# Final stage of a decoder step: unbroken second-row gathers, roots in three batches, six tiles summed by TensorE, a new tile order

## The chip, the core and the metric

The program runs on one core of one Trainium2 chip. The metric is the device time of one execution in microseconds (us). Before the change it is 1023.88 us, the median of three runs (1023.15, 1023.88 and 1028.37 us). The engines are called TensorE (PE in the profile, its weight loads PEld), VectorE (DVE), ScalarE (ACT), GpSimd (POOL) and SyncE (SP); a name with a q behind it is that engine's sequencer.

## The reference, cut to what matters

The whole program is one inference step of a one-layer decoder: an input projection, differential attention beside a short convolution, an output projection, and a mixture of 32 experts of which each token uses two. Only the end of it is touched by the change. It computes, in float32:

```python
def rmsnorm(x, g):
    y = xf * lax.rsqrt(jnp.mean(xf * xf, axis=-1, keepdims=True) + EPS)
    return y * g
...
    y = h + hier_moe(rmsnorm(h, norm_ffn), ...)   # two experts a token, each with a weight
...
    y_prompt = rmsnorm(xp, norm_final)[:, N_META:]
    y_sample = rmsnorm(xs, norm_final)
```

There are 1048 tokens (16 meta, 1024 prompt, 8 sample) of 1024 numbers each.

## The kernel before, in words

The tokens lie in NT = 9 tiles, one token a partition: tiles 0 to 7 have 128 rows, tile 8 has 24 (16 prompt rows and the 8 sample rows). The experts run over blocks of 96 token slots and store each block's output rows in a DRAM tensor, `expert_rows` (`y_dram` in the code). When the last block is stored, each token has two rows there, and the final stage makes h + w1 * row1 + w2 * row2 and normalises it. It works in these steps, tile by tile:

- **First rows.** POOL gathers row1 of each tile into `f_a` (L2245) while the last expert blocks run, all experts of these rows being stored by then, and SP loads h into `f_h` (L2241). DVE makes `f_a` = h + w1 * row1 (`first_sum`, L2266).
- **Second rows.** After the last block is stored, SP increments `s_ally` (L2064). POOL (`pool_f`, L2297) waits for it and gathers row2 of each tile into `f_b` (L2313), one indirect DMA a tile, 512 KB each (96 KB for tile 8).
- **Sum.** For the five tiles 0, 3, 6, 7 and 8, DVE makes `f_b` = w2 * row2 + `f_a` (L2362). For the four tiles of `BY_PE` = [1, 2, 4, 5], PE makes the sum in PSUM: the identity times `f_a` (L2375), then a diagonal matrix of the w2, made by DVE at L2273, times `f_b` (L2381). Each such tile fills a pair of PSUM banks with 2 x 512 columns, and there are four pairs in `f_bank`, so each pair is used once. The profile shows each of these fp32 multiplications as two records.
- **Squares.** ACT squares each tile and sums it along the row into `fsq`, in one instruction for a tile of DVE's (L2338) and in two halves for a tile of PE's (L2332). An extra ACTIVATION_READ_ACCUMULATOR record belongs to each.
- **Roots.** POOL's `root(i)` adds the two halves where PE made the tile (L2305), scales and adds EPS (L2307), and takes the power -0.5 (L2309), all on one column of `fsq`, each waiting for the one before it.
- **Norm.** DVE's `norm(i)` multiplies the sum by the root and by the gain into `f_h` (L2356; L2351 in two halves, out of PSUM, for a tile of PE's) and increments `s_fn`.
- **Output.** SP waits for `s_fn` to reach n + 1 and writes the tile out (L2282, L2284; tile 8 with two DMAs, L2286 and L2287).

The order of all this is written out by hand. Every engine goes through tiles 0 to 8. POOL's queue is the one that mixes two kinds of work: with LR = 4, gather i is followed by root i - 4, so gathers 0 to 4 go out in a row, then root 0, gather 5, root 1, gather 6, root 2, gather 7, root 3, gather 8, and roots 4 to 8:

```python
            for i in range(NT):
                ...
                if i >= LR:
                    root(i - LR)
            for i in range(NT - LR, NT):
                root(i)
```

DVE makes the sum of tile i (where it is DVE's) and then the norm of tile i - 2, so it is two tiles behind. ACT goes through the squares in order of the tiles, each one waiting for the one before it.

Of the kernel before, what the change touches and what calls it, by code (L numbers as in the profile page):

```python
# [39 lines left out]
NT = -(-TOK // P)  # L40
ROWS = [min(P, TOK - P * i) for i in range(NT)]
# [72 lines left out]
def step_kernel(nc, I, O):  # L114
# [15 lines left out]
    with ctx:  # L130
# [3 lines left out]
        def at(name, shape, dt, offset):  # L134
            return nc.alloc_sbuf_tensor_at(name, shape, dt, offset=offset)
# [20 lines left out]
        def C(name, rows=P):  # L156
            a, n = CAT[name]
            return cst[0:rows, a:a + n]
# [22 lines left out]
        gate_w = keep("gate_w", [P, 2, NT])  # L181
# [12 lines left out]
        r0 = region(200192)  # L194
# [103 lines left out]
        s_zero = sem("s_zero")  # L298
# [3 lines left out]
        s_pool = sem("s_pool")  # L302
# [257 lines left out]
        def store_tile(sp, i):  # L560
            M = ROWS[i]
            sp.wait_ge(s_hx, 2 * i + 2)
# [1306 lines left out]
        s_yst = [sem("s_yst0"), sem("s_yst1")]  # L1869
        s_ally = sem("s_ally")  # L1870
# [309 lines left out]
        def pe_m(pe):  # L2180
# [18 lines left out]
            def lists(pe):  # L2199
# [7 lines left out]
        f_h = [at(f"f_h{i}", [P, D], F32, r0 + 83456 + 4096 * i if i < 6 else r0 + 4096 * (i - 6)) for i in range(NT)]  # L2207
        f_a = [at(f"f_a{i}", [P, D], F32, (r_sc + 4096 * i + 128 * (i // 2)) if i < 3 else (r0 + 4096 * i) if i < 6 else o_s2 + 4096 * (i - 6))
               for i in range(NT)]
        f_b = [at(f"f_b{i}", [P, D], F32, r_o + 4096 * i if i < 6 else o_s2 + 4096 * (i - 3)) for i in range(NT)]  # L2210
        g_fin = at("g_fin", [P, D], F32, r0 + 49152)
        f_diag = at("f_diag", [P, NT, P], F32, r0 + 49152 + 4096)
        fsq = at("fsq", [P, NT, 4], F32, r0 + 49152 + 8704)
        s_fh = s_k4 + s_v4[0:1]
        FH0 = 16 * DEC * PAGES // 2
        s_fa = s_xg[0:3]
# [1 line left out]
        s_fy = [sem(f"s_fy{i}") for i in range(NT)]  # L2218
# [2 lines left out]
        s_fagain2, FS0 = s_rstd, NT  # L2221
        LR = 4
        s_fs = sem("s_fs")
        s_fdiag, FD0 = s_zero, 1
        s_fsum, FB0 = s_bias, 3
        s_fpe, FP0 = s_xn, NT
        BY_PE = [1, 2, 4, 5]
        f_bank = [(pj[0], pj[1]), (pj[3], pj[2]), (pj[4], pj[5]), (tp[0], tp[1])]
        s_fq = sem("s_fq")
        s_fr = sem("s_fr")  # L2230
        s_fn = sem("s_fn")
# [36 lines left out]

        def diagonals(dve):
            dve.wait_ge(s_more, 2)  # L2270
            for i in BY_PE:
                M = ROWS[i]
                dve.tensor_scalar(f_diag[0:M, i, :], C("ident", M), gate_w[0:M, 1, i:i + 1], None, ALU.mult).then_inc(s_fdiag, 1)  # L2273

        def sp_f(sp):

            def out(i):
                sp.wait_ge(s_fn, i + 1)
                r, o = i % RF, f_h[i]
                y = O["y_prompt"][0]  # L2280
                if i == 0:
                    sp.dma_start(y[0:P - META], o[META:P, :]).then_inc(s_fout[r], 16)  # L2282
                elif i < NT - 1:
                    sp.dma_start(y[P * i - META:P * (i + 1) - META], o[:]).then_inc(s_fout[r], 16)  # L2284
                else:
                    sp.dma_start(y[P * i - META:SEQ], o[0:TAIL, :]).then_inc(s_fout[r], 16)  # L2286
                    sp.dma_start(O["y_sample"].rearrange("b t d -> (b t) d"), o[TAIL:TAIL + DEC, :]).then_inc(s_fout[r], 16)  # L2287

            for i in range(NT):
                out(i)  # L2290
            for r in range(RF):
                tiles = len(range(r, NT, RF))
                sp.wait_ge(s_fout[r], FO0 + 16 * (tiles + (r == (NT - 1) % RF)))
            for s, v in ((s_kout, 48 * H), (s_vout, 48 * H), (s_cout, 48)):
                sp.wait_ge(s, v)

        def pool_f(pool, did):  # L2297
            pool.wait_ge(s_ally, 1)
            pool.wait_ge(s_more, 2)

            def root(i):
                M = ROWS[i]
                pool.wait_ge(s_fq, SQ[i])
                if i in BY_PE:
                    did(pool.tensor_tensor(fsq[0:M, i, 0:1], fsq[0:M, i, 0:1], fsq[0:M, i, 3:4], ALU.add))  # L2305
                    pool.wait_ge(s_pool, did.n[0])
                did(pool.tensor_scalar(fsq[0:M, i, 1:2], fsq[0:M, i, 0:1], 1.0 / D, EPS, ALU.mult, ALU.add))  # L2307
                pool.wait_ge(s_pool, did.n[0])
                pool.tensor_tensor(fsq[0:M, i, 2:3], fsq[0:M, i, 1:2], C("mhalf", M)[:, 0:1], ALU.pow).then_inc(s_fr, 1)  # L2309
# [10 lines left out]
        SQ = [i + 1 + sum(j <= i for j in BY_PE) for i in range(NT)]  # L2320

        def act_f(act):
            act.wait_ge(s_ally, 1)
            for i in range(NT):
                M = ROWS[i]
                if i >= 1:
                    act.wait_ge(s_fq, SQ[i - 1])
                if i in BY_PE:
                    n = BY_PE.index(i)
                    act.wait_ge(s_fpe, FP0 + n + 1)  # L2330
                    for b in range(2):
                        act.activation(f_a[i][0:M, 512 * b:512 * (b + 1)], f_bank[n][b][0:M, :], ACT.Square,  # L2332
                                       accum_out=fsq[0:M, i, 3 * b:3 * b + 1]).then_inc(s_fq, 1)
                        if b == 0:
                            act.wait_ge(s_fq, SQ[i] - 1)
                else:
                    act.wait_ge(s_fs, 1 + sum(j not in BY_PE for j in range(i)))
                    act.activation(f_a[i][0:M, :], f_b[i][0:M, :], ACT.Square, accum_out=fsq[0:M, i, 0:1]).then_inc(s_fq, 1)  # L2338

        def dve_f(dve, did):  # L2340
            dve.wait_ge(s_ally, 1)
            dve.wait_ge(s_dconst, 64)

            def norm(i):
                M = ROWS[i]
                dve.wait_ge(s_fr, i + 1)
                if i in BY_PE:
                    n = BY_PE.index(i)
                    for b in range(2):
                        part = slice(512 * b, 512 * (b + 1))  # L2350
                        ins = dve.scalar_tensor_tensor(f_h[i][0:M, part], f_bank[n][b][0:M, :], fsq[0:M, i, 2:3], g_fin[0:M, part], ALU.mult, ALU.mult)  # L2351
                        if b == 0:
                            did(ins)
                    ins.then_inc(s_fn, 1)
                else:
                    dve.scalar_tensor_tensor(f_h[i][0:M, :], f_b[i][0:M, :], fsq[0:M, i, 2:3], g_fin[0:M, :], ALU.mult, ALU.mult).then_inc(s_fn, 1)  # L2356

            for i in range(NT):
                M = ROWS[i]
                if i not in BY_PE:  # L2360
                    dve.wait_ge(s_fy[i], 16)
                    dve.scalar_tensor_tensor(f_b[i][0:M, :], f_b[i][0:M, :], gate_w[0:M, 1, i:i + 1], f_a[i][0:M, :],  # L2362
                                             ALU.mult, ALU.add).then_inc(s_fs, 1)
                if i >= 2:
                    norm(i - 2)
            for i in range(NT - 2, NT):
# [71 lines left out]
```

## Time and profile before

| | |
|---|---|
| median of three runs | 1023.88 us |
| the profiled execution, its own time | 1025.83 us |
| span of that execution, first to last instruction | 1024.0 us |
| what lies around the span | 1.83 us |
| mean granted TensorE clock | 0.962 of full |
| first gather of second rows issued | 988.15 us |
| last norm's start | 1019.62 us |

Times of the trace count from the span's start. The final stage is the stretch from about 988 us to 1024.0 us. PE is busy for 90% of the whole span, but for a third of the stretch from 996 to 1024 us. In a timeline row the first number is the start, the second how long the instruction or the merged group took; what stands in square brackets is how long the engine was idle ahead of it and who ended that. The granted clock is a share of full speed: 1.00 is 2.4 GHz, 0.50 is 1.2 GHz.

### The profile page before, as it was taken

What the parts mean: (1) busy time and instruction counts of PE and PEld (TensorE: products, weight loads), DVE (VectorE), ACT (ScalarE), POOL (GpSimd) and SP (SyncE); (2) the same over time, 40 slices, a digit from 0 to 9 for tenths busy, and PEclk for the clock granted to TensorE, in tenths of its full rate; (3) what the DMA queues carried; (4) which work ended last, traced back from release to release, by engine and by line L of the source; (5) the groups of instructions that cost most, each with busy time, mean ns of one, the idle gap of its engine ahead of it and who ended that gap; (6) DMA issues with size and microseconds to landing.
All of it is one profiled execution on the core that took longest, in us unless ns stands there. A gap on an engine that the chain in (4) does not pass through costs nothing. (4 is left out here: it accounts for less than half of the span.)

```text
span 1024.0 us, 13895 instructions
## 1 busy us (share of the span) xinstructions
PE 925.8 (90%) x4969; PEld 724.0 (71%) x4969; DVE 601.1 (59%) x1051; ACT 501.9 (49%) x869; POOL 230.9 (23%) x304
## 2 busy tenths in 40 slices
PE   3899999999999999977899999589999999999962
PEld 3799877888779877864578666467777777677731
DVE  4504523263316333467576315789899999898756
ACT  4523344333443434317422212548888888788613
POOL 1102223233213422313332201120110110110435
PEclk9999999999999999987999999679999999999977
DMA  7132222311232132254046442889999999999976
GB/s 244 39 107 76 88 73 58 110 53 57 73 112 88 36 94 59 95 157 158 1 156 210 160 148 107 357 268 397 392 393 393 400 391 386 395 392 388 344 275 235
DMA packets 88363, 203.92 MB, mean 199 GB/s; under 512 B 11903, under 2 KB 55231, under 8 KB 76006
## 3 DMA queue, kind: packets, MB, share of 16 engines
q1 hardware_dynamic: 77806, 169.99, 46.7%
q0 software_dynamic: 5984, 17.18, 5.0%
q10 hardware_dynamic: 4504, 15.85, 4.1%
q8 instruction: 41, 0.67, 0.3%
q14 instruction: 28, 0.23, 0.1%
HBM read 167.02 MB, written 39.99 MB: 202 GB/s over the span
## 5 line engine op out<-in xcount | busy, mean ns | idle before, releaser
L1002 PE MATMUL pj<-n_hi,w_hi 128*128 128x350 f32 (+1 forms) x576 | 198.8, 345 | 3.6 <-DVE n_lo L1322 3.6
L1002 PE MATMUL pj<-n_lo,w_hi 128*128 128x350 f32 (+1 forms) x576 | 188.4, 327 | 0.0
L1002 PE MATMUL pj<-n_hi,w_lo 128*128 128x350 f32 (+1 forms) x576 | 187.6, 326 | 0.0
L1918 DVE TENSOR_TENSOR e_lo<-e_raw,e_hig 128x2048 fp32r<-128x2048 f32 x64 | 145.8, 2281 | 0.0
L1002 PEld LDWEIGHTS pj<-n_hi,w_hi 128*128 128x128 f32 x576 | 109.8, 191 | 32.4 <-issue 30.6
L1284 DVE CUSTOM_DVE_ANT_0 sc<-pj,strip 128x512 f32<-128x512 f32 (+5 forms) x120 | 60.9, 544 | 119.0 <-PE pj L1068 77.6
L1914 ACT ACTIVATE e_hig<-e_raw 128x2048 fp32r<-128x2048 f32 x64 | 122.5, 1917 | 8.9 <-DMA e_raw<-in_w_up 8.8
L1002 PEld LDWEIGHTS pj<-n_lo,w_hi 128*128 128x128 f32 x576 | 110.0, 191 | 0.6
L1002 PEld LDWEIGHTS pj<-n_hi,w_lo 128*128 128x128 f32 x576 | 109.8, 191 | 0.7 <-issue 0.6
L1966 PE MATMUL pj<-e_hig,xT_hi 128*96 128x512 f32 x256 | 105.1, 410 | 0.0
L1966 PE MATMUL pj<-e_hig,xT_lo 128*96 128x512 f32 x256 | 101.6, 397 | 0.0
L1966 PE MATMUL pj<-e_lo,xT_hi 128*96 128x512 f32 x256 | 101.2, 396 | 0.0
L696 POOL TENSOR_TENSOR w_lo<-w_raw,w_hi 128x1024 fp32r<-128x1024 f32 x21 | 50.3, 2393 | 203.1 <-ACT w_hi L771 203.1
L1923 POOL DMA_INDIRECT xg<-normed,slot_tok x32 | 33.1, 1035 | 237.7 <-PE tp L1941 222.8
L1918 DVE TENSOR_TENSOR e_lo<-e_raw,e_hid 128x2048 fp32r<-128x2048 f32 x32 | 73.1, 2284 | 2.1 <-ACT e_hid L1914 2.1
L1068 PE MATMUL pj<-kT,qT 64*128 64x512 f32 (+5 forms) x240 | 55.6, 541 | 14.3 <-DVE ust L1284 14.3
L1914 ACT ACTIVATE e_hid<-e_raw 128x2048 fp32r<-128x2048 f32 x32 | 61.2, 1912 | 2.2 <-DMA e_raw<-in_w_down 2.2
L1263 DVE RECIPROCAL ust<-ust 128x2 f32<-128x2 f32 (+1 forms) x36 | 5.8, 160 | 96.2 <-ACT sc L938 96.2
L938 ACT ACTIVATE sc<-sc,ust 128x128 f32<-128x128 f32 (+8 forms) x72 | 58.0, 811 | 3.3 <-DVE ust L1290 3.3
L1966 PEld LDWEIGHTS pj<-e_hig,xT_lo 128*96 128x96 f32 x256 | 41.7, 163 | 18.2 <-issue 0.2
L1966 PEld LDWEIGHTS pj<-e_hig,xT_hi 128*96 128x96 f32 x256 | 43.7, 171 | 13.7 <-issue 0.5
L1966 PEld LDWEIGHTS pj<-e_lo,xT_hi 128*96 128x96 f32 x256 | 42.0, 164 | 13.9 <-issue 0.3
(288 smaller groups left out, 1643.7 us busy)
## 6 DMA issues: line engine op xcount, KB each, us to landing
e_raw<-in_w_gate SPq DMA_DIRECT2D x32, 1024.0 KB, 18.4
e_raw<-in_w_up SPq DMA_DIRECT2D x32, 1024.0 KB, 15.6
e_raw<-in_w_down SPq DMA_DIRECT2D x32, 1024.0 KB, 20.2
w_raw<-in_w_in SPq DMA_DIRECT2D x24, 512.0 KB, 4.0
expert_rows<-yo ACTq DMA_DIRECT2D x32, 384.0 KB, 8.0
expert_rows<-logits SPq DMA_DIRECT2D x26, 384.0 KB, 4.5
wo_raw<-in_w_out SPq DMA_DIRECT2D x8, 512.0 KB, 5.8
k_page<-in_cache_k SPq DMA_DIRECT2D x16, 256.0 KB, 3.6
```

The costliest lines, as they stand in the source:

```text
L696: eng.tensor_tensor(w_lo[w][:], w_raw[w][:], w_hi[w][:].bitcast(F32), ALU.subtract).then_inc(s_wlo, 1)
L938: act.activation(sc[s % SB][0:M, c, 0:keys(i)], sc[s % SB][0:M, c, 0:keys(i)], ACT.Exp, bias=ust[0:M, s % UB, 8 + c:9 + c], accum_out=ust[ ...
L1002: ins = pe.matmul(pj[g % 2][:, 0:tn], ws[w][:, P * k:P * (k + 1)], x[:, k, t0:t0 + tn], start=(m == 0), stop=(m == 23))
L1068: pe.matmul(pj[2 + c][0:M, 0:kn], qT[h % 2][DH * c:DH * (c + 1), P * i:P * i + M], kT[h % 2][DH * c:DH * (c + 1), k0:k0 + kn], start=True, ...
L1263: did(dve.reciprocal(ust[0:M, x, 12:14], ust[0:M, x, 10:12]))
L1284: dve.tensor_tensor_reduce(out=sc[s % SB][0:M, c, k0:k0 + kn], in0=pj[2 + c][0:M, 0:kn], in1=strip[0:M, m0:m0 + kn], scale=1.0, scalar=-3. ...
L1914: act.activation(e_hi(par, q), e_raw[r][:, q, :], ACT.Copy).then_inc(s_hi[q], 1)
L1918: eng.tensor_tensor(e_lo[r][:, q, :], e_raw[r][:, q, :], e_hi(par, q).bitcast(F32), ALU.subtract).then_inc(s_lo[q], 1)
L1923: pool.indirect_dma_start(xg[r][0:CB, :], None, hn_dram, bass.IndirectOffsetOnAxis(ap=slot_tok[0:CB, n:n + 1], axis=0), bounds_check=TOK - ...
L1966: ins = pe.matmul(gu_bank[par][0:CB, :].rearrange("p (q f) -> p q f", q=2), x[:, par, k, :], w[:, 0:2, FF * k:FF * (k + 1)], start=(k == 0 ...
```

## The change

- The order of the tiles becomes `ORD` = [0, 1, 8, 3, 4, 5, 7, 2, 6] on all engines; n is a tile's place in that order.
- PE sums six tiles, `BY_PE` = [1, 3, 5, 7, 2, 6] (DVE keeps 0, 8 and 4). The banks are still four pairs: tile 2 takes the pair of tile 1, and tile 6 the pair of tile 3. So PE's `residual(k)` for k = 4 and 5 waits until the norm of that earlier tile has been taken out of the bank.
- POOL issues all nine gathers one behind the other and waits directly for the stores, not for SP's `s_ally`. The roots follow in three batches of places 0 to 4, 5 to 6 and 7 to 8. Each batch is three instructions on 5, 2 or 2 columns of `fsq`, which is turned round so that a batch's columns lie together, and is cleared first.
- DVE makes the sums of a batch, then the norms of the batch before.

```diff
-        fsq = at("fsq", [P, NT, 4], F32, r0 + 49152 + 8704)
+        fsq = at("fsq", [P, 4, NT], F32, r0 + 49152 + 8704)
...
-        BY_PE = [1, 2, 4, 5]
+        BY_PE = [1, 3, 5, 7, 2, 6]
+        ORD = [0, 1, 8, 3, 4, 5, 7, 2, 6]
+        BATCHES = [(0, 5), (5, 7), (7, 9)]
...
         def diagonals(dve):
             dve.wait_ge(s_more, 2)
+            dve.memset(fsq[:], 0.0).then_inc(s_fdiag, 1)
...
-            def out(i):
-                sp.wait_ge(s_fn, i + 1)
+            def out(n, i):
+                sp.wait_ge(s_fn, n + 1)
...
-            for i in range(NT):
-                out(i)
+            for n, i in enumerate(ORD):
+                out(n, i)
...
         def pool_f(pool, did):
-            pool.wait_ge(s_ally, 1)
+            for w in range(2):
+                pool.wait_ge(s_yst[w], 16 * (NE // 2))
             pool.wait_ge(s_more, 2)
...
-            for i in range(NT):
+            for i in ORD:
                 M = ROWS[i]
                 pool.indirect_dma_start(f_b[i][0:M, :], None, y_dram,
                                         bass.IndirectOffsetOnAxis(ap=addr[0:M, NT + i:NT + i + 1], axis=0)).then_inc(s_fy[i], 16)
-                if i >= LR:
-                    root(i - LR)
-            for i in range(NT - LR, NT):
-                root(i)
...
+            for a, b in BATCHES:
+                pool.wait_ge(s_fq, SQ[ORD[b - 1]])
+                did(pool.tensor_tensor(fsq[:, 0, a:b], fsq[:, 0, a:b], fsq[:, 3, a:b], ALU.add))
+                pool.wait_ge(s_pool, did.n[0])
+                did(pool.tensor_scalar(fsq[:, 1, a:b], fsq[:, 0, a:b], 1.0 / D, EPS, ALU.mult, ALU.add))
+                pool.wait_ge(s_pool, did.n[0])
+                pool.tensor_tensor(fsq[:, 2, a:b], fsq[:, 1, a:b], C("mhalf")[:, 0:b - a], ALU.pow).then_inc(s_fr, 1)
...
         def act_f(act):
             act.wait_ge(s_ally, 1)
-            for i in range(NT):
+            act.wait_ge(s_fdiag, FD0)
+            for n, i in enumerate(ORD):
...
             def norm(i):
                 M = ROWS[i]
-                dve.wait_ge(s_fr, i + 1)
+                n = ORD.index(i)
+                dve.wait_ge(s_fr, 1 + [b > n for a, b in BATCHES].index(True))
...
+            for a, b in BATCHES:
+                for i in ORD[a:b]:
+                    if i not in BY_PE:
+                        total(i)
+                if a > 0:
+                    for i in ORD[a0:a]:
+                        norm(i)
+                a0 = a
+            for i in ORD[a0:]:
                 norm(i)
...
-            for n, i in enumerate(BY_PE):
+
+            def residual(k):
+                i = BY_PE[k]
                 M = ROWS[i]
+                if k >= 4:
+                    pe.wait_ge(s_fn, ORD.index(BY_PE[k - 4]) + 1)
                 for b in range(2):
-                    pe.matmul(f_bank[n][b][0:M, :], C("ident", M)[:, 0:M], f_a[i][0:M, 512 * b:512 * (b + 1)], start=True, stop=False)
+                    pe.matmul(f_bank[k % 4][b][0:M, :], C("ident", M)[:, 0:M], f_a[i][0:M, 512 * b:512 * (b + 1)], start=True, stop=False)
+
+            for k in range(4):
+                residual(k)
             pe.wait_ge(s_fdiag, FD0 + len(BY_PE))
-            for n, i in enumerate(BY_PE):
+            for k, i in enumerate(BY_PE):
                 M = ROWS[i]
+                if k >= 4:
+                    residual(k)
                 pe.wait_ge(s_fy[i], 16)
                 for b in range(2):
-                    ins = pe.matmul(f_bank[n][b][0:M, :], f_diag[0:M, i, 0:M], f_b[i][0:M, 512 * b:512 * (b + 1)], start=False, stop=True)
+                    ins = pe.matmul(f_bank[k % 4][b][0:M, :], f_diag[0:M, i, 0:M], f_b[i][0:M, 512 * b:512 * (b + 1)], start=False, stop=True)
                 ins.then_inc(s_fpe, 1)
```

The squares and norms read and write `f_bank[k % 4]` and `fsq[:, c, n]` in the same way (`total` is the old line 2362 in a function of its own).

## Rows read from the trace of the kernel before

**Rows 1.** The chain of waits in order of time: start us, us, what

```profile
988.78 7.73 PE pj L2375 x12
996.51 1.72 PE tp L2375 x4
998.23 1.73 PE pj L2381 x4
...
1000.04 0.70 ACT f_a L2332 x2
...
1002.84 1.04 POOL f_b L2313
...
1005.22 6.97 DMA f_b<-expert_rows,addr
...
1019.62 1.27 DVE f_h L2356
```

**Rows 2.** The timeline, POOL's gathers and roots

```profile
988.15 1.35 POOL L2313 DMA_INDIRECT f_b<-expert_rows,addr  x1 [14.12 <-SPq L2064]
...
996.47 2.02 POOL L2313 DMA_INDIRECT f_b<-expert_rows,addr  x1 [0.19 <-issue]
...
1001.54 0.18 POOL L2305 TENSOR_TENSOR fsq<-fsq 128x1 f32<-128x1 f32 x1 [3.05 <-ACT f_a L2332]
...
1002.09 0.57 POOL L2309 TENSOR_TENSOR fsq<-fsq,cst 128x1 f32<-128x1 f32 x1
...
1014.82 1.25 POOL L2307 TENSOR_SCALAR fsq<-fsq 128x1 f32<-128x1 f32 x1 [2.18 <-ACT f_a L2338]
```

**Rows 3.** The timeline, other engines

```profile
1003.20 1.06 ACT L2338 ACTIVATE f_a<-f_b 128x1024 f32<-128x1024 f32 x1
...
1004.38 0.60 ACT L2332 ACTIVATE f_a<-pj 128x512 f32<-128x512 f32 x1
...
1007.19 1.28 DVE L2356 SCALAR_TENSOR_TENSOR f_h<-f_b,fsq,g_fin 128x1024 f32<-128x1024 f32 x1 [0.71 <-POOL fsq L2309]
...
1008.39 1.28 DVE L2362 SCALAR_TENSOR_TENSOR f_b<-f_b,gate_w,f_a 128x1024 f32<-128x1024 f32 x1
...
1013.41 1.40 DVE L2351 SCALAR_TENSOR_TENSOR f_h<-tp,fsq,g_fin 128x512 f32<-128x512 f32 x2
...
1014.73 1.26 DVE L2362 SCALAR_TENSOR_TENSOR f_b<-f_b,gate_w,f_a 24x1024 f32<-24x1024 f32 x1
...
1021.30 0.36 SPq L2287 DMA_DIRECT2D out_y_sample<-f_h  x1
```

**Rows 4.** Groups of POOL's instructions, the whole span, shapes kept apart

```profile
L751 POOL TENSOR_TENSOR crstd<-mean_eps,cst 128x9 f32<-128x9 f32 x1 | 1.8, 1835 | 0.1
...
L749 POOL TENSOR_SCALAR mean_eps<-cssq 128x9 f32<-128x9 f32 x1 | 0.2, 208 | 0.1
```

**Rows 5.** DMA issue to landing: gathers at L2313, then output writes at L2284

```profile
DMA to landing us min/median/max: 4.5/6.2/7.0
...
DMA to landing us min/median/max: 2.6/3.8/5.8
```

**Rows 6.** Windows: stretch, length, busy PE, PEld, DVE, ACT, POOL, granted clock, DMA, GB/s

```profile
973.00:974.00 1.00, 0.07 (x1) 0.00 (x0) 1.00 (x2) 0.90 (x2) 0.88 (x1) 1.00 1.07 434
...
976.00:977.00 1.00, 0.45 (x2) 0.28 (x2) 0.15 (x1) 0.33 (x1) 0.00 (x0) 0.70 1.03 360
977.00:978.00 1.00, 0.74 (x2) 0.59 (x3) 0.21 (x1) 0.00 (x0) 0.00 (x0) 0.50 1.02 320
...
983.00:984.00 1.00, 0.00 (x0) 0.00 (x0) 0.33 (x1) 0.81 (x2) 0.00 (x0) 0.89 0.24 90
...
993.00:994.00 1.00, 1.00 (x3) 0.51 (x2) 1.00 (x1) 0.00 (x0) 0.69 (x2) 0.77 0.87 320
...
1005.00:1006.00 1.00, 0.48 (x2) 0.00 (x0) 0.93 (x2) 0.94 (x4) 0.82 (x2) 1.00 0.61 106
...
1010.00:1011.00 1.00, 0.00 (x0) 0.00 (x0) 0.32 (x1) 0.91 (x2) 0.83 (x3) 0.77 1.03 422
```

More of the change, by code:

```diff
@@ L2223, in step_kernel @@
         s_fs = sem("s_fs")
-        s_fdiag, FD0 = s_zero, 1
+        s_fdiag, FD0 = s_zero, 2
         s_fsum, FB0 = s_bias, 3
         s_fpe, FP0 = s_xn, NT
-        BY_PE = [1, 2, 4, 5]
+        BY_PE = [1, 3, 5, 7, 2, 6]
+        ORD = [0, 1, 8, 3, 4, 5, 7, 2, 6]
+        BATCHES = [(0, 5), (5, 7), (7, 9)]
         f_bank = [(pj[0], pj[1]), (pj[3], pj[2]), (pj[4], pj[5]), (tp[0], tp[1])]
@@ L2297, in pool_f @@
         def pool_f(pool, did):
-            pool.wait_ge(s_ally, 1)
+            for w in range(2):
+                pool.wait_ge(s_yst[w], 16 * (NE // 2))
             pool.wait_ge(s_more, 2)
[L2301 to L2309, printed above, removed]
-            for i in range(NT):
+            for i in ORD:
                 M = ROWS[i]
@@ L2314, in pool_f @@
                                         bass.IndirectOffsetOnAxis(ap=addr[0:M, NT + i:NT + i + 1], axis=0)).then_inc(s_fy[i], 16)
-                if i >= LR:
-                    root(i - LR)
-            for i in range(NT - LR, NT):
-                root(i)
-        SQ = [i + 1 + sum(j <= i for j in BY_PE) for i in range(NT)]
+            for a, b in BATCHES:
[5 more added lines that the diff above has]
+                pool.tensor_tensor(fsq[:, 2, a:b], fsq[:, 1, a:b], C("mhalf")[:, 0:b - a], ALU.pow).then_inc(s_fr, 1)
+        SQ = {i: n + 1 + sum(j in BY_PE for j in ORD[0:n + 1]) for n, i in enumerate(ORD)}
         def act_f(act):
             act.wait_ge(s_ally, 1)
-            for i in range(NT):
+            act.wait_ge(s_fdiag, FD0)
+            for n, i in enumerate(ORD):
                 M = ROWS[i]
-                if i >= 1:
-                    act.wait_ge(s_fq, SQ[i - 1])
+                if n >= 1:
+                    act.wait_ge(s_fq, SQ[ORD[n - 1]])
                 if i in BY_PE:
-                    n = BY_PE.index(i)
-                    act.wait_ge(s_fpe, FP0 + n + 1)
+                    k = BY_PE.index(i)
+                    act.wait_ge(s_fpe, FP0 + k + 1)
                     for b in range(2):
-                        act.activation(f_a[i][0:M, 512 * b:512 * (b + 1)], f_bank[n][b][0:M, :], ACT.Square,
-                                       accum_out=fsq[0:M, i, 3 * b:3 * b + 1]).then_inc(s_fq, 1)
+                        act.activation(f_a[i][0:M, 512 * b:512 * (b + 1)], f_bank[k % 4][b][0:M, :], ACT.Square,
+                                       accum_out=fsq[0:M, 3 * b, n:n + 1]).then_inc(s_fq, 1)
                         if b == 0:
@@ L2336, in act_f @@
                 else:
-                    act.wait_ge(s_fs, 1 + sum(j not in BY_PE for j in range(i)))
-                    act.activation(f_a[i][0:M, :], f_b[i][0:M, :], ACT.Square, accum_out=fsq[0:M, i, 0:1]).then_inc(s_fq, 1)
+                    act.wait_ge(s_fs, 1 + sum(j not in BY_PE for j in ORD[0:n]))
+                    act.activation(f_a[i][0:M, :], f_b[i][0:M, :], ACT.Square, accum_out=fsq[0:M, 0, n:n + 1]).then_inc(s_fq, 1)
         def dve_f(dve, did):
@@ L2345, in norm @@
                 M = ROWS[i]
-                dve.wait_ge(s_fr, i + 1)
+                n = ORD.index(i)
+                dve.wait_ge(s_fr, 1 + [b > n for a, b in BATCHES].index(True))
                 if i in BY_PE:
-                    n = BY_PE.index(i)
+                    k = BY_PE.index(i)
                     for b in range(2):
                         part = slice(512 * b, 512 * (b + 1))
-                        ins = dve.scalar_tensor_tensor(f_h[i][0:M, part], f_bank[n][b][0:M, :], fsq[0:M, i, 2:3], g_fin[0:M, part], ALU.mult, ALU.mult)
+                        ins = dve.scalar_tensor_tensor(f_h[i][0:M, part], f_bank[k % 4][b][0:M, :], fsq[0:M, 2, n:n + 1], g_fin[0:M, part], ALU.mult, ALU.mult)
                         if b == 0:
@@ L2355, in norm, with total @@
                 else:
-                    dve.scalar_tensor_tensor(f_h[i][0:M, :], f_b[i][0:M, :], fsq[0:M, i, 2:3], g_fin[0:M, :], ALU.mult, ALU.mult).then_inc(s_fn, 1)
-            for i in range(NT):
+                    dve.scalar_tensor_tensor(f_h[i][0:M, :], f_b[i][0:M, :], fsq[0:M, 2, n:n + 1], g_fin[0:M, :], ALU.mult, ALU.mult).then_inc(s_fn, 1)
+            def total(i):
                 M = ROWS[i]
[L2360 to L2366, printed above, removed]
+                dve.wait_ge(s_fy[i], 16)
+                dve.scalar_tensor_tensor(f_b[i][0:M, :], f_b[i][0:M, :], gate_w[0:M, 1, i:i + 1], f_a[i][0:M, :],
+                                         ALU.mult, ALU.add).then_inc(s_fs, 1)
+            for a, b in BATCHES:
[7 more added lines that the diff above has]
+            for i in ORD[a0:]:
                 norm(i)
```

## The prediction

> **What bounds the kernel now.** I read the chain of waits of the last 40 us first. From 988.78 the path to the end is this: PE's residuals of its four tiles (7.73 + 1.72 us), PE's sum of tile 1 (1.73), ACT's square of tile 1 from 1000.04, POOL's root 1, and only then POOL's gather of tile 6 at 1002.84. Root 2 and the gather of tile 7 follow, whose data take 6.97 us from 1005.22. Behind that come DVE's sum, ACT's square, a root that takes long, and the last norm, from 1019.62 to 1020.89 [rows 1]. So a gather stands behind a root in POOL's queue, and that costs the end. The timeline of POOL shows it too: the gathers start at 988.15, but the one of tile 5 only at 996.47, and root 1 only at 1001.54 after 3.05 us of waiting for ACT [rows 2]. DVE, ACT and PE all idle in this stretch; it is bound by latency, and one must follow the new chain link by link.
>
> **Part 1, the gathers.** With no roots between them, take 1.35 us an issue, from the first row; the long end is 2.02 us [rows 2]. Landing takes 4.5 to 7.0 us, median 6.2 [rows 5]. Tile 4 (fifth) then lands at 988.15 + 4 x 1.35 + 6.2 = 999.8, tile 5 at 1001.1, tile 7 at 1002.5, tile 6 (ninth) at 1005.2. At the long ends (2.02 and 7.0) it is 1003.2 for tile 4 and 1007.3 for tile 7. At present tile 7 lands at 1012.2 (1005.22 + 6.97). The direct wait for the stores leaves out one hop by SP; I count nothing for it, since PE starts at 988.78 by way of DVE's first sums [rows 1], which this does not touch.
>
> **Part 2, up to the first batch of roots.** PE's first four residuals are as many as before, and the sum of tile 1 is ready for ACT at 1000.04 as before. Then ACT squares in the new order 1, 8, 3, 4 (0 is long done). A tile of DVE's takes 1.18 us (1003.20 to 1004.38) [rows 3]; one of PE's 1.42 us, that is from 1000.04 to the root's start at 1001.54 [rows 1, 2] less 0.08 to wake POOL. So 1.42 + 1.18 + 1.42 + 1.18 = 5.2, and batch 1 begins at 1005.3. PE's sum of tile 3 is ready 1.72 us after that of tile 1, at 1001.7, before ACT asks for it at 1002.6. Tile 4's sum is ready at 999.8 + 1.3 = 1001.1, before 1004.1; with the long ends it is 1004.5, which costs 0.4.
>
> A root of one column takes 1.12 us now: from 1001.54 to the power's end at 1002.66 [rows 2]. The power on nine columns takes 1.835 us, against 0.57 on one, so 0.16 us a column; the multiply-add on nine takes 0.208, so nothing to speak of [rows 4, 2]. Five columns: 1.12 + 4 x 0.16 = 1.76. **Roots 1 are there at 1007.1.** At present norm 0 leaves long before that; nothing of the end hangs on it.
>
> **Part 3, norms, and the banks.** DVE now has 9 norms in a row. One of DVE's own tiles takes 1.20 us from start to start (1007.19 to 1008.39), one of PE's 1.32 (1013.41 to 1014.73, itself 1.40) [rows 3]. The norm of tile 0 ends at 1008.3, that of tile 1 at 1009.7. Only then may PE write tile 2's residual into the bank of tile 1. This is the wait that the change adds, and behind it PE's queue holds all that is left of it: residual 2, sum 2, residual 6, sum 6. At 1.72 us each, the length of four records at full clock [rows 1], that is 6.9 us of PE on the path. At full clock: start 1009.8, sum 2 ends at 1013.2, residual 6 may start then (norm 3 has ended at about 1012.2), and sum 6 is ready for ACT at 1016.9 with the pipeline's tail of 0.2. Square 1.42, wake 0.08, root of two columns 1.28: 1019.7. Norms 2 and 6: 1.32 + 1.40, end at 1022.4. That is 1022.4 - 1020.9 = **+1.5 us**. DVE has done the norm of tile 7 by 1016.1 and waits for nothing else.
>
> **Part 4, the last write.** Now the last write is 32 KB, issued at 1021.30 [rows 3], and the span ends at 1024.0. In the new order it is a tile of 512 KB. Such a write lands 2.6 us after its issue at least, median 3.8 [rows 5]; the small one has at most 2.7 us up to the span's end, part of it SP's closing work. The difference lies between 0 and 2.2 us. I take **+1.0**, near the low end, since the last two writes have few others beside them.
>
> **Part 5, the clock.** PE's other tiles end at 1000.0 + 3 x 1.72 = 1005.1, so PE stands still from 1005.1 to 1009.8. In the trace the granted clock fell at 976.4, 3.3 us after PE stopped at 973.07 (with a short burst of work between), and at 1010.5, 5.0 us after it stopped at 1005.5 [rows 6]. A gap of 4.7 us lies between, nearer the second, but PE does little in it. After a restart the clock rose at 993.5, 4.7 us after 988.78, and in another place at 983.2, some 6 us after PE took up its work in the window from 977 [rows 6]. So the likeliest is that PE begins tile 2 at half clock or falls to it at once, and works so for some 4.7 us, which does 2.35 us' worth of work: **+2.35**. The ends are 0 and, if the clock stays low over all of the chain, 6.9.
> The Trainium skill (TensorE: Matmul & The Clock Gate, "Loop structure matters more than you think") says that a loop in which PE waits for data between bursts loses the clock, while copying out of PSUM does not by itself. By that rule the new wait costs about what is counted here; without it the sum would be +2.5 us.
>
> **What costs nothing.** The memset and two more diagonals (DVE, after 988.8) lie before DVE's first sum, for which it waits 3 us on a gather; without that cover they would cost below 1 us. Batch 2 of the roots is asked for at about 1008.2 and needed at 1013.5. A root of one column beside a DVE instruction with all operands in SBUF took 1.25 us for its multiply-add [rows 2, 3] against the 0.2 of a free one, and even with two such delays it is there in time. Batch 3 meets an idle DVE.
> The Trainium skill (GPSIMD Engine Reference, "Key points") puts this down to SBUF interfaces that POOL shares with DVE. By that rule a root beside five norms in SBUF could be held for all of them; here only tiles 0, 8 and 4 are such, with a tile out of PSUM between each, so the sum stays.
> The writes leave one per 1.2 to 1.4 us from 1008.3 on, when the gathers have landed.
>
> **Sum.** 1.5 + 1.0 + 2.35 = +4.9 us. Against the profiled execution (span 1024.0, its own time 1025.83) that gives 1030.7 us; it is 1.9 us above the median of the runs, so from the median it is 1023.88 + 4.9 = **1028.8 us**. A measurement can tell about 0.5%, 5.1 us, from no change; this is just inside.
>
> **The rivals.**
> - *The clock holds* (or falls so late that PE has rewarmed). For it: the fall at 1010.5 came 5.0 us after the stop, and gathers that land late would draw PE's work for tiles 5 and 7 into the gap. Against: the gap is over the 3.3 us of the other fall. +2.5 us, 1026.4. Chance 0.25.
> - *The clock stays low longer.* Its place is PE's four pieces for tiles 2 and 6, its price half a us for each us at low clock. With the 6 us of the second rise it costs 3.0 to 3.1, so +5.6, 1029.5; up to the chain's end 6.9, so +9.4, 1033.3. It decides the sign of what can be measured from a clock cost of 2.6 us on. For it: the windows from 976 to 983. Against: the rise at 993.5 under unbroken work, which this chain is too. Chance 0.17.
> - *The banks do not bind, DVE does*: nine norms from 1007.1 take 3 x 1.20 + 6 x 1.32 = 11.5 us, end 1018.6, 2.3 us earlier than now; with the last write -1.3 us, 1022.6. Against: root batch 3 would have to be there at 1016.0, 3.7 us before my chain allows. Chance 0.08. This is also a floor: over 5.1 us of gain needs the first batch itself 4 us earlier, which PE's residuals and ACT's squares don't give.
> - *My case*, chance 0.50, with its own range 1027.5 to 1030.
>
> **How the numbers follow.** The range takes in my case, the held clock with a us below it, and most of the long low clock: 1024.6 to 1032.0; the DVE-bound case and the worst clock are left out. Slower by over 0.5%: 0.17 and some 0.15 of my case. Faster by over 0.5%: 0.04, for an error in the floor. The rest, 0.64, is within 0.5%.
>
> **What would show it.** In the new profile: nine gathers one behind the other, the last issued before 1002; the first power on 128x5 at about 1006 and 1.2 us long; PE idle from about 1005, released by DVE's norm (L2351's successor) at about 1009.8; a granted clock of 0.5 from about 1010 to 1014.5; the last power near 1021; the last DVE norm ending near 1024.8. I am wrong if PE resumes without a wait for DVE, if the clock row shows 1.00 through tiles 2 and 6, or if gathers land so late that ACT waits for tile 4.

## The result, and the profile after

The changed kernel takes 1028.93 us (median of 18 runs, 1025.72 to 1032.37) against 1023.88 us of the kernel before (18 runs): a ratio of 1.0043, with a 95% interval of 1.0030 to 1.0056. By the ratio it is slower by some 4.4 us; the two medians lie 5.1 us apart. The profiled execution has a span of 1027.5 us.

The start of the final stage moves from one profile to the next by about as much: PE's first residual came at 988.78 us in the profile of before, at 987.57 in the one of after, and between 984.9 and 989.3 in those of E1 to E7 below, none of which changes anything ahead of it. So profiles are compared here by **the stretch**: the time from PE's first residual to the end of the span. It was 35.2 us before and is 39.9 us after, 4.7 us more.

The chain of waits after the change, the pieces that matter (start us, us, what):

```profile
987.57 8.37 PE pj L2383 x12
...
999.47 0.70 ACT f_a L2329 x2
...
1004.76 0.21 POOL fsq L2310
...
1005.35 1.21 POOL fsq L2314
...
1006.58 1.29 DVE f_h L2354
1007.87 1.33 DVE f_h L2349 x2
...
1009.24 3.78 PE pj L2383 x4
1013.02 2.27 PE pj L2394 x4
1015.30 1.72 PE pj L2383 x4
1017.02 1.73 PE pj L2394 x4
...
1018.83 0.70 ACT f_a L2329 x2
...
1023.01 1.32 DVE f_h L2349 x2
```

Up to ACT's square of tile 1 at 999.47 it is the chain of [rows 1]. From there it no longer goes through a gather. It goes through the batch of roots, 1.21 us for the power on five columns, two norms, and back to PE at 1009.24: two pieces for tile 2 of 3.78 and 2.27 us, and two for tile 6 of 1.72 and 1.73. The last norm starts at 1023.01.

The timeline shows what was behind and ahead of each (in brackets, how long the engine stood still before it, and who ended that):

```profile
998.37 0.94 POOL L2306 DMA_INDIRECT f_b<-expert_rows,addr  x1 [0.30 <-issue]
998.50 1.28 DVE L2359 SCALAR_TENSOR_TENSOR f_b<-f_b,gate_w,f_a 128x1024 f32<-128x1024 f32 x1 [2.49 <-DMA f_b<-expert_rows,addr]
...
1009.24 3.78 PE L2383 MATMUL pj<-f_a,cst 128*128 128x512 f32 x4 [4.72 <-DVE f_h L2349]
...
1021.60 2.73 DVE L2349 SCALAR_TENSOR_TENSOR f_h<-pj,fsq,g_fin 128x512 f32<-128x512 f32 x4 [6.09 <-POOL fsq L2314]
```

The ninth gather is issued at 998.37, where the ninth of before started at 1007.37. The sum of tile 4 starts at 998.50, long before ACT wants it. PE stood still for 4.72 us for DVE's norm of tile 1, and DVE for 6.09 us, in front of its last two norms.

The windows of one us (stretch, length, busy PE, PEld, DVE, ACT and POOL, granted clock, DMA share, GB/s), to be held against [rows 6]:

```profile
1004.00:1005.00 1.00, 0.52 (x2) 0.00 (x0) 0.00 (x0) 0.97 (x3) 0.20 (x1) 1.00 0.01 4
...
1007.00:1008.00 1.00, 0.00 (x0) 0.00 (x0) 1.00 (x2) 0.56 (x2) 0.29 (x1) 0.60 0.00 0
...
1009.00:1010.00 1.00, 0.76 (x1) 0.50 (x2) 1.00 (x2) 0.00 (x0) 0.00 (x0) 0.50 0.93 274
...
1013.00:1014.00 1.00, 1.00 (x3) 0.48 (x2) 1.00 (x2) 0.00 (x0) 0.00 (x0) 0.50 1.01 401
1014.00:1015.00 1.00, 1.00 (x3) 0.39 (x3) 1.00 (x3) 0.00 (x0) 0.00 (x0) 0.99 1.01 406
```

PE stops at 1004.5, and the clock falls to half at 1007.2, ahead of the restart. It is back at full speed at 1014.0, 4.8 us behind the restart. Residual 2 alone takes 3.78 us at half clock, where residual 6 takes 1.72.

The full writes land as follows (issue to landing), and SP waits 2.2 us for the last one:

```profile
DMA to landing us min/median/max: 2.6/2.7/3.2
```

```profile
SPq L2298 <- DMA out_y_prompt<-f_h: 2.2, 1, 2.2
```

### The profile page after: what moved, and what is told of

The parts are those of the page before. It is cut to its first block and busy times, and to the rows that moved or that the text cites. A ratio compares the mean times of both kernels' runs of the same rounds, so it can differ in the third digit from the quotient of the medians.

```text
span 1027.5 us, 13921 instructions
## 1 busy us (share of the span) xinstructions
PE 934.3 (91%) x4985; PEld 728.7 (71%) x4985; DVE 596.5 (58%) x1054; ACT 503.7 (49%) x873; POOL 223.5 (22%) x291
```

## The experiments

All were timed against the kernel before on the same chip, E1 to E6, E8 and E9 in five rounds each. "The changed kernel" is the one of the result. The table gives what the profile of each shows, in us from PE's first residual; the first three columns are the start of ACT's square of tile 1, the end of the last norm, and the end of the span (the stretch).

| kernel | square of 1 | last norm ends | stretch | ratio to before, 95% interval |
|---|---|---|---|---|
| before | 11.3 | 32.1 | 35.2 | 1 |
| changed | 11.9 | 36.8 | 39.9 | 1.0043 (1.0030 to 1.0056) |
| E1, PE kept busy | 11.4 | 33.9 | 37.0 | 1.0012 (1.0001 to 1.0023) |
| E2, gathers alone | 10.5 | 30.5 | 33.5 | 0.9986 (0.9973 to 0.9999) |
| E3, single roots | 12.0 | 30.3 | 33.5 | 0.9972 (0.9959 to 0.9985) |
| E4, banks used once | 10.5 | 30.7 | 34.1 | 0.9977 (0.9957 to 0.9996) |
| E5, E4 spread out | 11.5 | 29.3 | 32.8 | 0.9973 (0.9961 to 0.9984) |
| E6, batches 3-2-2-2 | 11.1 | 30.7 | 33.9 | 0.9981 (0.9970 to 0.9993) |
| E7, small last write | 11.9 | 36.8 | 39.1 | not timed in rounds |
| E8, E5 and a warm start | 9.1 | 27.4 | 30.8 | 0.9960 (0.9945 to 0.9974) |
| E9, before and a warm start | 9.0 | 30.7 | 33.8 | 0.9991 (0.9979 to 1.0002) |

Each row is one profile, and the first column differs, though up to there PE does the same work in all but E8 and E9. In these nine the clock came back to full speed 3.1 us (E4) to 6.1 us (E3) after the first residual, and that moves the square of tile 1 from 10.5 to 12.0 us. A difference between two stretches has to be read with this column beside it. Differences in the text are taken before rounding. The new order of the tiles was not varied by a run of its own; E3 to E6 keep it and are all faster than before, so it does not explain the loss.

**E1: the wait, but not the cold clock.** The changed kernel with five multiplications by zero behind the sum of tile 7:

```diff
             dve.memset(fsq[:], 0.0).then_inc(s_fdiag, 1)
+            dve.memset(f_diag[:, 0, :], 0.0).then_inc(s_fdiag, 1)
...
+                if k == 3:
+                    for x in range(5):
+                        b = x % 2
+                        ins = pe.matmul(f_bank[k % 4][b][0:M, :], f_diag[0:M, 0, 0:M], f_b[i][0:M, 512 * b:512 * (b + 1)], start=False, stop=(x >= 3))
                 ins.then_inc(s_fpe, 1)
```

> The changed kernel, with five more multiplications on PE behind the sum of tile 7: a diagonal of zeros times row2 of tile 7, added to tile 7's own banks, so nothing changes in the result. They fill about 4.3 us (five of 0.86) of the 4.7 us in which PE waits for the norm of tile 1. Nothing else changes; ACT's square of tile 7 comes some 4.3 us later, and its norm is not due before about 1013. Theory (the wait costs twice, once as a wait and once as a fallen clock): the granted clock stays at 1.00 through tiles 2 and 6, PE's stretch from its restart to ACT's last square shrinks from 9.6 us to about 7.1, and the time is 2.5 us under the changed kernel, 1.0024 of the kernel before on about 1.0043. Rival (the clock falls for another reason, or PE's records at half clock are not on the path): PE's stretch and the time stay within 0.5 us of the changed kernel.

The timeline, PE's filling, its restart and ACT's last square, and the windows:

```profile
1004.13 4.46 PE L2399 MATMUL tp<-f_b,f_diag 128*128 128x512 f32 x10
...
1008.62 1.98 PE L2384 MATMUL pj<-f_a,cst 128*128 128x512 f32 x4
...
1015.85 0.60 ACT L2330 ACTIVATE f_a<-pj 128x512 f32<-128x512 f32 x1 [2.02 <-PE pj L2395]
```

```profile
1007.00:1008.00 1.00, 1.00 (x4) 0.38 (x2) 1.00 (x3) 0.00 (x0) 0.00 (x0) 1.00 0.00 0
...
1009.00:1010.00 1.00, 1.00 (x3) 0.38 (x2) 1.00 (x2) 0.97 (x4) 0.00 (x0) 1.00 0.87 324
```

The clock stays at 1.00, and from the restart to ACT's last square it takes 7.23 us (1008.62 to 1015.85) instead of 9.59 (1009.24 to 1018.83). That is 2.4 us for the clock. The time is 0.3% under that of the changed kernel, about 3.2 us by the two ratios, and the stretch 2.9 us shorter; 0.5 of that is the earlier square of tile 1. What PE multiplied there was worth nothing; that it was busy was worth 2.4 us. E1 is still not faster than before: the clock is only a part of the cost. The wait for norm 1 is left in it, and E3, E4 and E6 take it away.

**E2: the gathers alone.** The kernel before, with

```diff
-                if i >= LR:
-                    root(i - LR)
-            for i in range(NT - LR, NT):
+            for i in range(NT):
                 root(i)
```

> The kernel before with one part of the change alone: all nine second-row gathers issued in a row, then the nine roots, one tile each, in the old order of tiles, with PE's four tiles and each bank used once. Theory (the roots in POOL's queue were what held the gathers, and the gain was lost by the rest of the change): tile 7 lands at about 1005 instead of 1012.2; the end is then set by DVE, whose 8 norms and 3 sums from about 1003 on take some 14 us, so the last norm ends near 1017 to 1018 instead of 1020.9: 3 to 4 us faster than before, ratio about 0.997. Rival (POOL's roots, one each, wait behind DVE's instructions in SBUF and become the bound, or the data land late as nine gathers share the queue): the time stays within 1 us of before.

It is faster, by 1.4 us on the ratio and 1.7 us in the stretch (0.7 of that is the earlier square of tile 1), half or less of the 3 to 4 us expected. The timeline shows why:

```profile
997.21 0.91 POOL L2313 DMA_INDIRECT f_b<-expert_rows,addr  x1 [0.30 <-issue]
...
999.08 1.28 DVE L2354 SCALAR_TENSOR_TENSOR f_h<-f_b,fsq,g_fin 128x1024 f32<-128x1024 f32 x1 [6.72 <-issue]
...
1008.37 1.27 DVE L2360 SCALAR_TENSOR_TENSOR f_b<-f_b,gate_w,f_a 128x1024 f32<-128x1024 f32 x1
...
1010.97 2.42 POOL L2307 TENSOR_SCALAR fsq<-fsq 128x1 f32<-128x1 f32 x1 [0.65 <-ACT f_a L2336]
...
1014.06 1.28 DVE L2354 SCALAR_TENSOR_TENSOR f_h<-f_b,fsq,g_fin 128x1024 f32<-128x1024 f32 x1 [0.72 <-POOL fsq L2309]
```

The ninth gather is issued at 997.21, and gathers landed 4.8 to 6.6 us after their issue in this run, so all rows are there by 1004. But DVE makes the sum of tile 7 only at 1008.37. In POOL's queue root 0 now stands behind all nine gathers, so norm 0 starts at 999.08, 12.2 us after the first residual where it was 7.5 in the kernel before (996.31). From there DVE works to 1013.34 with one pause of 0.45 us, and the sum of tile 7 stands behind that work. And one of POOL's multiply-adds took 2.42 us, beside the sum of tile 8 and the norm of tile 6, so that DVE stood still for 0.72 us before the norm of tile 7. The gathers were indeed held by the roots; what came next was DVE's own work in its hand-written order, begun later because root 0 now waits for the gathers, with POOL's small instructions stretched beside it. So the theory holds in kind and the rival's first half holds with it.

**E3: single roots.** The changed kernel, one line:

```diff
-        BATCHES = [(0, 5), (5, 7), (7, 9)]
+        BATCHES = [(n, n + 1) for n in range(NT)]
```

The same list also orders DVE's sums, so those of tiles 8 and 4 now stand behind norms; in E6 below that order stays.

> The changed kernel with nine batches of one tile each instead of three of five, two and two. The tile order, PE's six tiles and the reuse of two pairs of banks stay. Theory (the batch of five is what makes the reuse of the banks expensive, since the norm of tile 1 must wait for the squares of tiles 8, 3 and 4): norm 1 starts at about 1003 instead of 1007.8, PE resumes without more than about 0.5 us of waiting and at full clock, and the last norm ends about 8 us earlier than in the changed kernel (sum: 4.7 us of waiting, 2.5 of clock, 0.2 of the wider power): 3 to 4 us faster than the kernel before, ratio 0.996 to 0.997. Rival (nine single roots on POOL, 1.1 us each and held up beside DVE's instructions, are what the batches are there to avoid): the roots come late, DVE waits for them, and the time is no better than the changed kernel's less 2 us.

```profile
1001.36 1.41 DVE L2349 SCALAR_TENSOR_TENSOR f_h<-pj,fsq,g_fin 128x512 f32<-128x512 f32 x2 [0.72 <-POOL fsq L2314]
...
1002.83 1.98 PE L2383 MATMUL pj<-f_a,cst 128*128 128x512 f32 x4 [0.18 <-DVE f_h L2349]
...
1003.40 1.03 POOL L2310 TENSOR_TENSOR fsq<-fsq 128x1 f32<-128x1 f32 x1 [0.34 <-ACT f_a L2329]
...
1007.75 1.98 PE L2383 MATMUL pj<-f_a,cst 128*128 128x512 f32 x4 [1.22 <-DVE f_h L2349]
```

Norm 1 starts at 1001.36, 15.8 us behind the first residual where it was 20.2 in the changed kernel. PE waits 0.18 us for it, and 1.22 us for the norm of tile 3, and the clock stays at 1.00. The time is 2.9 us under before and some 7 us under the changed kernel. The rival has its part: POOL's add at 1003.40 took 1.03 us instead of 0.2, and the last norm ends 6.4 us earlier than in the changed kernel, not 8. But the batch of five is what made the change slower, as E6 confirms with other batches and nothing else changed: with six tiles on PE, two pairs of banks used twice and the same order of tiles, single roots are faster than before.

**E4: each pair of banks once.** The changed kernel, with

```diff
-        BY_PE = [1, 3, 5, 7, 2, 6]
+        BY_PE = [1, 3, 5, 7]
...
+            for i in ORD:
+                if i not in BY_PE:
+                    total(i)
             for a, b in BATCHES:
-                for i in ORD[a:b]:
-                    if i not in BY_PE:
-                        total(i)
```

> The changed kernel with four tiles on PE (1, 3, 5, 7), so that each pair of banks is used once; DVE makes the sums of tiles 2 and 6 as well, all five of its sums ahead of its first norm, in a stretch where it idles for 6.8 us. Batches and order stay. Theory (the reuse of banks sets the end): batch 1 of the roots at the same time as in the changed kernel, root 3 at about 1012 instead of 1021.6, and DVE works without a break from norm 0 to the last norm, 5 x 1.20 + 4 x 1.32 = 11.3 us, so the last norm ends 6.4 us earlier than in the changed kernel and the time is about 2 us under the kernel before, ratio 0.998. Rival (the last batch waits for something else, such as the landing of tiles 2 and 6 or ACT's nine squares): the last norm ends within 2 us of the changed kernel's.

```profile
1000.34 2.53 DVE L2359 SCALAR_TENSOR_TENSOR f_b<-f_b,gate_w,f_a 128x1024 f32<-128x1024 f32 x2 [2.98 <-DMA f_b<-expert_rows,addr]
...
1000.60 1.09 POOL L2310 TENSOR_TENSOR fsq<-fsq 128x5 f32<-128x5 f32 x1 [3.92 <-ACT f_a L2335]
...
1001.78 1.16 POOL L2312 TENSOR_SCALAR fsq<-fsq 128x5 f32<-128x5 f32 x1
...
1004.26 1.28 DVE L2354 SCALAR_TENSOR_TENSOR f_h<-f_b,fsq,g_fin 128x1024 f32<-128x1024 f32 x1 [1.38 <-POOL fsq L2314]
...
1013.12 2.46 DVE L2354 SCALAR_TENSOR_TENSOR f_h<-f_b,fsq,g_fin 128x1024 f32<-128x1024 f32 x2
```

The batches are as in the changed kernel, and it is 2.4 us faster than before. From 1004.26 DVE norms nine tiles without a break until 1015.58, 11.3 us, as worked out. The last norm ends 6.0 us earlier than in the changed kernel. So the second use of the banks is the other half of the same wait: either undone is enough. What holds it back now is seen in POOL's rows. The add and the multiply-add took 1.09 and 1.16 us instead of 0.20 and 0.21, beside the two sums of DVE that start at 1000.34, so the first norm comes some 1.8 us later than the squares would allow.

**E5: E4 spread out.** E4 with a first batch of three, and the sums of tiles 2 and 6 behind the third and fourth norm:

```diff
-        BATCHES = [(0, 5), (5, 7), (7, 9)]
+        BATCHES = [(0, 3), (3, 5), (5, 7), (7, 9)]
...
+            for i in (0, 8, 4):
+                total(i)
+            for n, i in enumerate(ORD):
+                norm(i)
+                if n in (2, 3):
+                    total(ORD[n + 5])
```

> The kernel of e4 (each pair of banks used once, five sums on DVE) with four batches of roots, of three, two, two and two tiles, and DVE's sums of tiles 2 and 6 put behind its third and fourth norm instead of ahead of the first. Counted from the first residual on PE, e4's first norm comes after 19.4 us, of which 2.0 went to POOL's adds standing still beside DVE's sums of tiles 2 and 6. Theory (what bounds e4 is when the first root is there, and from there on DVE's unbroken work): the first batch waits for tile 8's square alone, so the first norm comes about 14.5 us after the first residual, DVE then works 5 x 1.20 + 4 x 1.32 + 2 x 1.20 = 13.7 us, and the stretch from the first residual to the end of the span is 14.5 + 13.7 + 3.2 = 31.5 us instead of 34.1 in e4 and 35.2 in the kernel before: some 2.5 us under e4, 3.7 us under the kernel before, ratio 0.996. Rival (small batches on POOL are held up beside DVE's norms, and DVE waits for them as in e3): DVE idles for over 2 us in all behind its first norm, and the stretch is 33.5 us or more.

```profile
1003.94 0.88 POOL L2314 TENSOR_TENSOR fsq<-fsq,cst 128x3 f32<-128x3 f32 x1
...
1004.86 1.28 DVE L2354 SCALAR_TENSOR_TENSOR f_h<-f_b,fsq,g_fin 128x1024 f32<-128x1024 f32 x1 [3.44 <-POOL fsq L2314]
...
1016.11 2.46 DVE L2354 SCALAR_TENSOR_TENSOR f_h<-f_b,fsq,g_fin 128x1024 f32<-128x1024 f32 x2
```

DVE works from 1004.86 to 1018.57 without a break, 13.7 us to the tenth; the rival, that it would idle beside small batches, falls. But the stretch is 32.8 us, not 31.5. The expectation's own sum was short: from the square of tile 1 at 11.5, two squares take 2.6, the wake 0.1 and a root of three columns 1.4, which makes 15.6, as measured, and not 14.5. Against E4 the stretch is 1.4 us shorter, though the square of tile 1 came 1.0 us later in it, so counted from that square it is 2.4. The ratios (0.9973 and 0.9977) don't tell the two apart.

**E6: a shorter wait.** The changed kernel with only `BATCHES = [(0, 3), (3, 5), (5, 7), (7, 9)]`.

> The changed kernel with four batches, of three, two, two and two tiles, instead of three of five, two and two; six tiles on PE and the reuse of banks stay. Theory (PE's wait for the norm of tile 1 is what costs, and the clock falls only if that wait is long): the first batch comes with the square of tile 8, norm 1 ends about 3 us earlier than in the changed kernel, PE waits 1.5 to 2 us instead of 4.7, the granted clock stays at 1.00, and the stretch from the first residual to the end of the span is about 34.4 us instead of 39.9: some 5 us under the changed kernel, ratio to the kernel before 0.998 to 1.000. Rival (only unbroken work holds the clock; a wait of 1.5 us is enough to lose it): the clock falls to 0.50 in tiles 2 and 6, PE's stretch from the restart to ACT's last square stays above 9 us, and the gain is 3 us at most.

```profile
1006.68 1.98 PE L2383 MATMUL pj<-f_a,cst 128*128 128x512 f32 x4 [1.50 <-DVE f_h L2349]
```

```profile
1005.00:1006.00 1.00, 0.18 (x1) 0.00 (x0) 1.00 (x3) 0.94 (x4) 0.67 (x3) 1.00 0.00 0
...
1007.00:1008.00 1.00, 1.00 (x3) 0.38 (x2) 1.00 (x2) 0.92 (x4) 0.00 (x0) 1.00 0.90 328
```

PE waits 1.50 us and the clock holds. The stretch is 33.9 us, 6.0 under the changed kernel. Between waits of 4.72 and 1.50 us, 3.2 us apart, the stretch differs by 6.0 and the square of tile 1 by 0.8, which leaves 5.2: the wait, and some 2 us of clock on top. That agrees with what E1 took away by another way.

**E7: the size of the last write.** The changed kernel; the last write, of tile 6, takes 8 of its 128 rows, and the other 120 are left out of the output:

```diff
+                    m = 8 if n == NT - 1 else P
-                    sp.dma_start(y[P * i - META:P * (i + 1) - META], o[:]).then_inc(s_fout[r], 16)
+                    sp.dma_start(y[P * i - META:P * i - META + m], o[0:m, :]).then_inc(s_fout[r], 16)
```

> The changed kernel, but the last write, of tile 6, takes 8 rows (32 KB) instead of 128 (512 KB); the other 120 rows of that tile are left out of the output. By the prediction's term the time from the end of the last norm to the end of the span should be 1.0 us shorter than the changed kernel's 3.2 us. By what the two profiles show (3.1 us behind two small writes, 3.2 us behind a large one) the size of the write hardly matters, and it should be 2.8 us or more.

The waits of SP's queue:

```profile
SPq L2299 <- DMA out_y_prompt<-f_h: 1.4, 1, 1.4
```

The same for the kernel before, where SP waits for the small write of tile 8:

```profile
SPq L130 <- DMA out_y_sample<-f_h: 1.2, 1, 1.2
```

SP waits 1.4 us instead of 2.2, and from the end of the last norm (1023.23) to the end of the span (1025.6) it is 2.4 us, 0.8 less than the 3.2 of the changed kernel. So the first expectation (1.0) is nearly met: the size matters, by 0.8 us. The kernel before needs 3.1 us behind its last norm in spite of its small writes. By its rows, its last write is the second of two and is issued 0.4 us behind the norm's end (1020.89 to 1021.30), and SP's close behind its landing takes 1.1 us to the span's end, against 0.6 in E7 and in the changed kernel. No run tries this by itself. The price of the large write was about right; what it replaces was not as cheap as the prediction had it. This profile is also a second one of the changed kernel up to its last write: PE waits 4.72 us again, and residual 2 takes 3.78 us again.

**E8: a warm start.** E5, with five multiplications of constants into a bank not yet in use, ahead of PE's wait for the first sums:

```diff
         def pe_f(pe):
+            for x in range(5):
+                pe.matmul(tp[0][:, :], C("ident"), cst[:, 0:512], start=(x == 0), stop=(x == 4))
```

> The kernel of e5, with five multiplications of constants on PE (into a bank that the first residual of tile 7 starts anew) ahead of the wait for the first residual. PE has nothing to do there for some 5 us, and in all profiles so far its first residuals then run at half clock for 4 to 6 us. Theory (the clock that fell in the gap ahead of the stage delays the square of tile 1, on which the first batch of roots hangs): the clock is 1.00 at the first residual or soon behind it, ACT's first square of tile 1 comes some 9 us after the first residual instead of 11.5, all behind it as much earlier, so the stretch from the first residual to the span's end is 30.5 us instead of 32.75 in e5, and the ratio to the kernel before is about 0.995. Rival (with PE faster, the landing of tiles 3 and 4 or DVE's sums become the bound): under 1 us of this is seen. A second rival: the five multiplications themselves run late or slowly and push the first residual back by over 1 us, which takes the gain away.

```profile
978.18 4.45 PE L2371 MATMUL tp<-cst 128*128 128x512 f32 x10
...
985.71 5.42 PE L2381 MATMUL pj<-f_a,cst 128*128 128x512 f32 x12 [3.07 <-DVEq L2177]
...
994.76 0.60 ACT L2329 ACTIVATE f_a<-pj 128x512 f32<-128x512 f32 x1 [2.54 <-PE pj L2392]
...
999.37 1.28 DVE L2354 SCALAR_TENSOR_TENSOR f_h<-f_b,fsq,g_fin 128x1024 f32<-128x1024 f32 x1 [1.34 <-POOL fsq L2314]
```

```profile
985.00:986.00 1.00, 0.29 (x1) 0.29 (x2) 0.82 (x4) 0.00 (x0) 1.00 (x1) 1.00 0.00 0
```

The clock is 1.00 from the first residual on. (The expectation has it low for 4 to 6 us in all profiles so far; it was 3.1 to 6.1.) Twelve records of residuals take 5.42 us instead of the 7.73 of [rows 1], the square of tile 1 comes after 9.1 us, and the stretch is 30.8 us, 2.0 less than E5 and 4.4 less than before. The first rival shows in small: PE waits for data once (1.65 us), with no effect on the end. This is the fastest kernel of the study: 1020.11 us, ratio 0.9960; its interval overlaps that of E5.

**E9: the same, in the kernel before.**

> The kernel before with nothing but the same five multiplications of constants ahead of PE's first residual. Theory: in the kernel before, the gathers of tiles 6 and 7 hang on root 1, root 1 on the square of tile 1, and this on PE's residuals, which ran at half clock for 4.7 us; at full clock all of this comes up to 2.3 us earlier, and so does the end, ratio 0.998. Rival (POOL's gathers are paced by their own landing and DVE's order, not by PE): less than 0.5 us is seen.

```profile
990.53 5.42 PE L2377 MATMUL pj<-f_a,cst 128*128 128x512 f32 x12 [2.88 <-DVEq L2177]
...
999.48 0.60 ACT L2332 ACTIVATE f_a<-pj 128x512 f32<-128x512 f32 x1 [3.52 <-PE pj L2383]
...
1004.66 1.03 POOL L2313 DMA_INDIRECT f_b<-expert_rows,addr  x1 [0.18 <-issue]
...
1012.51 1.29 DVE L2362 SCALAR_TENSOR_TENSOR f_b<-f_b,gate_w,f_a 128x1024 f32<-128x1024 f32 x1 [0.97 <-DMA f_b<-expert_rows,addr]
```

The square of tile 1 comes after 9.0 us instead of 11.3, and the gather of tile 7 is issued after 14.1 us instead of 16.4, so the gathers did hang on PE's clock. But its data landed 7.8 us later instead of 7.0, and DVE's sum starts 22.0 us behind the first residual instead of 23.4. The stretch is 1.4 us shorter. The ratio, 0.9991, has an interval that takes in 1; by the time alone this is not decided.

## Why the prediction held, point by point

- **The gathers.** The ninth was to be issued before 1002 and was at 998.37. The landings do not show on the chain. E2 shows that they were worth something by themselves, 1.4 us.
- **The first batch.** Counted from the square of tile 1, the first norm was to come after 7.1 us, and comes after 7.1 (999.47 to 1006.58). The power on five columns was to take 1.2 us, and takes 1.20. One date is off in the prediction without effect: by its own steps batch 2 was needed at 1013.3, not 1013.5.
- **The banks.** PE was to stand still for 4.7 us, and does for 4.72. That this wait is what costs is shown from three sides: by E4 (no second use of a bank), by E3 and E6 (an earlier norm 1), each faster than before.
- **The clock.** It was to be low for some 4.7 us behind the restart and cost 2.35 us. It rose 4.8 us behind it, and E1 puts the price at 2.4. The Trainium skill (TensorE: Matmul & The Clock Gate, "Loop structure matters more than you think") has it that a long wait between bursts is what cools PE, and multiplications that follow at once keep it warm; by E1 and E6 the trace agrees, at 2.4 us for a wait of 4.72 us and nothing for one of 1.50.
- **What was mis-sized.** Two terms, in opposite senses. The last write, put at +1.0, came out at +0.1 (3.17 us behind the last norm against 3.11): E7 puts the size of the write at 0.8 us, but the ending of before with its two small writes took as long, for which E7 has only the reading of rows. And the part up to the last norm, put at 1.5 + 2.35 = 3.85 us, came out at 4.7. Of that difference 0.6 us is the clock at the first residuals, which rose 6.0 us behind the first of them in this execution and 4.7 in that of before. I had counted that stretch as equal, and it differs by up to 1.5 us from profile to profile. The sum, +4.9 us against 4.7 in the profiles and 4.4 on the ratio, is nearer than its terms because 0.9 too much and 0.8 too little cancel, which is luck. So is the median, 1028.93 against the 1028.8 forecast: by the ratio it would be 1028.3. The prediction gave 0.64 to a time within 0.5% of before, and the ratio, 1.0043, is within it, though its interval is clear of 1.
- **The rivals.** The held clock and the longer low clock are refuted for two executions, that of the result and that of E7, where the clock fell at 1006.1 and was back at 1012.9, 4.8 us behind the restart at 1008.1. That the clock would fall was the likelier case and no sure one: in the kernel before the clock held for 5.0 us after PE stopped (1005.5 to 1010.5), longer than this wait. The DVE-bound end does not come about here, but is just what E4 and E5 have: 11.3 and 13.7 us without a break.

## What to carry to other kernels

Batching small steps saves their fixed costs only where nobody waits for the first of them; before a buffer is used a second time, look at what its release now stands behind, here the squares of three other tiles. When a wait as long as the one here, 4.7 us, is put in front of TensorE, count it twice, once as a wait and once as a slower clock behind it, and remember that work worth nothing, put into the gap, can be worth having. And when an order written out by hand is freed at one place, as the gathers were, the next engine's order (here DVE's sums behind its norms) has to be changed with it.

## What the runs showed of the hardware that was not expected

- The granted clock fell 2.7 us after PE stopped in the changed kernel (1004.5 to 1007.2), but held through 3.1 us of standstill in E8 (982.6 to 985.7) and through waits of 1.2 to 1.7 us in E3, E6 and E8. In both, PE had worked without a break for over 8 us ahead of the gap (from 973.8 in E8, from 987.6 in the changed kernel), so a break in the work ahead of the gap is not what sets the two apart. Where PE stayed idle to the end of the program, the fall came between 2.1 us (changed kernel, 1018.7 to 1020.8) and 5.0 us (before, 1005.5 to 1010.5) after its stop. The delay thus differs from stop to stop, the 3.1 us held in E8 lie inside that range, and what sets it is left open.
- POOL's small instructions took about 1 us longer beside a DVE instruction with all operands in SBUF: 1.09 and 1.16 us in E4 instead of 0.20, 2.42 us in E2 beside two of them. Beside DVE's norms that read PSUM they took 0.18 or 0.19 in E2 and E4, but an add took 0.98 us in E1 and 1.18 in E6, and a multiply-add 1.25 in E5 and in E8, and why is open. The Trainium skill (GPSIMD Engine Reference, "Key points") says that POOL shares its SBUF interfaces with VectorE, with contention where a VectorE instruction has two inputs in SBUF; the trace agrees for the instructions with all operands in SBUF, and in E4 it cost some 1.8 us of the path.
- The writes of 512 KB in the changed kernel, with only other writes about, landed 2.6 to 3.2 us behind their issue; SP's wait for the 32 KB write of E7 was 0.8 us shorter.
